# Moving the sums of the output gate from the state-space stage of a two-block kernel into its first output projection

## What was changed

The loads of the gate's weights leave GpSimd's queue and the state-space chunks. SyncE now issues them between the weight loads of O1, 32 loads into three buffers instead of two, one each at beats 11, 12, 14, 15, ... 57 of O1's 64 units. VectorE runs `gate_mac` at the same beats; TensorE sums a quarter (512 columns) at beats 21, 33, 45 and 57 and spreads it three beats later; ScalarE copies it out. Bias and `g_post` are applied to a quarter at a time. The eviction of O1 multiplies by the gate only for the last quarter; the first three are copied as they are and multiplied in place later (`gate_mult`). The squares of T no longer wait for the gate's sums.

```diff
+GATE_BEAT = [11 + 3 * n // 2 for n in range(32)]
+GSUM_BEAT = [GATE_BEAT[8 * q + 7] for q in range(4)]
...
-    GS = at("gate_w", 160, [P, 2, 2, NCOL])
-    GAC = at("gate_sum", 188.5, [P, NCOL])
+    GS = at("gate_w", 168, [P, 3, 2, NCOL])
+    GAC = at("gate_sum", 180, [P, NCOL])
...
+            def gate_load(b):
+
+                for n in range(32):
+                    if GATE_BEAT[n] == b:
+                        if n >= 3:
+                            sp.wait_ge(gate_used, n - 2)
+                        col = 2 * D + (n // 8) * NCOL
+                        sp.dma_start(GS[:, n % 3], w_of["w_ada"][:, 2 * (n % 8):2 * (n % 8) + 2, col:col + NCOL]
+                                     ).then_inc(gate_in[n % 3], 16)
+
             sp.wait_ge(h_turned, 8)
-            sp.dma_start(XR[:], dram["x"][0].rearrange("(t p) d -> p t d", p=P)).then_inc(xr_in, 16)
-            for r in range(1, 4):
-                load("O1", cO + 2 * r, 0, "w_out", r * NCOL, NCOL, kt0=KT)
-                load("O1", cO + 2 * r + 1, 0, "w_out", r * NCOL, NCOL)
+            for j in range(1, 8):
+                if j == 2:
+                    sp.dma_start(XR[:], dram["x"][0].rearrange("(t p) d -> p t d", p=P)).then_inc(xr_in, 16)
+                load("O1", cO + j, 0, "w_out", (j // 2) * NCOL, NCOL, kt0=KT if j % 2 == 0 else 0,
+                     side=lambda u: gate_load(8 * j + u))
...
-            def gate_sum(q, bank):
-
-                pe.wait_ge(gate_used, q * 8 + 8)
-                for k in range(4):
-                    o = nc.tensor.matmul(bank[:, k:k + 1], GAC[:, k * P:(k + 1) * P], con("one")[:, 0:1],
-                                         start=True, stop=True)
-                o.then_inc(gsum_done, 1)
-
-            def ssd_hooks(g, q=None, free=None):
-                hk = {0: lambda: ssd_cb(g), 1: lambda: (ssd_off(g, 1), ssd_rows(g, 0)), 2: lambda: ssd_rows(g, 1),
+            def ssd_hooks(g):
+                return {0: lambda: ssd_cb(g), 1: lambda: (ssd_off(g, 1), ssd_rows(g, 0)), 2: lambda: ssd_rows(g, 1),
                       3: lambda: (ssd_y(g, 0), ssd_rows(g, 2)), 4: lambda: (ssd_y(g, 1), ssd_rows(g, 3)),
                       5: lambda: ssd_y(g, 2), 6: lambda: ssd_y(g, 3)}
-                if q is not None:
-                    hk[4] = lambda: (ssd_y(g, 1), ssd_rows(g, 3), pe.wait_ge(acc_free[3], free), gate_sum(q, ACC[3]))
-                return hk
...
+            def gate_sum(q):
+
+                pe.wait_ge(gate_used, q * 8 + 8)
+                if q == 0:
+                    pe.wait_ge(h_lo, 32)
+                for k in range(4):
+                    o = nc.tensor.matmul(SB[q][:, k:k + 1], GAC[:, k * P:(k + 1) * P], con("one")[:, 0:1],
+                                         start=True, stop=True)
+                o.then_inc(gsum_done, 1)
+
             def gate_rows(b):
 
-                pe.wait_ge(y_ok, 8)
-                pe.wait_ge(mod_ok, 5)
+                pe.wait_ge(mod_ok, 5 + b)
...
+            def gate_beats(j):
+
+                def beat(b):
+                    for q in range(4):
+                        if b == GSUM_BEAT[q]:
+                            gate_sum(q)
+                        if b == GSUM_BEAT[q] + 3:
+                            gate_rows(q)
+                return {u: (lambda u=u: beat(8 * j + u)) for u in range(UPC)}
+
+            chunk("S", cS + 2, 2, hooks={7: lambda: turn_half(T, tn_ok, 2, 0, 0, (y_ok, 8))})
...
-                act.wait_ge(gsum_done, 4)
...
-            def gate_mac(g, par, x):
-
-                n = g * 4 + x
-                dve.wait_ge(gate_in[x % 2], g * 32 + (x // 2 + 1) * 16)
-                if par == 0 and x == 0:
-                    if not (isinstance(g, int) and g == 0):
-                        dve.wait_ge(gsum_done, g // 2 if isinstance(g, int) else gate_q(g))
+            def gate_mac(n):
+
+                dve.wait_ge(gate_in[n % 3], (n // 3 + 1) * 16)
+                if n % 8 == 0:
+                    if n:
+                        dve.wait_ge(gsum_done, n // 8)
                 else:
                     dve.wait_ge(gate_used, n)
                 for kk in range(2):
-                    w, c_ = GS[:, x % 2, kk, :], vec("c", 2 * (4 * par + x) + kk)
-                    if par == 0 and x == 0 and kk == 0:
+                    w, c_ = GS[:, n % 3, kk, :], vec("c", 2 * (n % 8) + kk)
+                    if n % 8 == 0 and kk == 0:
                         seq(dve.tensor_scalar(GAC[:], w, c_, None, ALU.mult))
                         continue
                     o = dve.scalar_tensor_tensor(GAC[:], w, c_, GAC[:], ALU.mult, ALU.add)
                         seq(o)
                 o.then_inc(gate_used, 1)
 
-            def gate_out(q, bank):
+            def gate_col_out(q):
 
                 dve.wait_ge(gsum_done, q + 1)
-                dve.tensor_copy(MOD[:, 5, bass.ds(q * 4, 4)], bank[:, 0:4]).then_inc(gate_col, 1)
-
-            def gate_cols():
-
-                gate_out(3, SB[3])
-                dve.wait_ge(gate_col, 4)
-                seq(dve.tensor_tensor(MOD[:, 5], MOD[:, 5], vec("b_ada", 32, 16), ALU.add))
-                dve.tensor_tensor(MOD[:, 4], MOD[:, 5], vec("g_post", 0, 16), ALU.mult).then_inc(mod_ok, 1)
+                s_ = slice(4 * q, 4 * q + 4)
+                dve.tensor_tensor(MOD[:, 5, s_], SB[q][:, 0:4], vec("b_ada", 32 + 4 * q, 4), ALU.add).then_inc(gate_col, 1)
+                dve.wait_ge(gate_col, q + 1)
+                dve.tensor_tensor(MOD[:, 4, s_], MOD[:, 5, s_], vec("g_post", 4 * q, 4), ALU.mult).then_inc(mod_ok, 1)
+
+            def gate_mult(q):
+
+                dve.wait_ge(gg_ok, q + 1)
+                s_ = slice(q * NCOL, (q + 1) * NCOL)
+                for t in range(NT):
+                    seq(dve.tensor_tensor(O[:, t, s_], O[:, t, s_], GG[:, s_], ALU.mult))
+
+            def gate_beats(j, more={}):
+
+                def beat(s):
+                    if s in more:
+                        more[s]()
+                    for n in range(32):
+                        if GATE_BEAT[n] == 8 * j + s:
+                            gate_mac(n)
+                    for q in range(4):
+                        if GSUM_BEAT[q] + 4 == 8 * j + s:
+                            gate_col_out(q)
+                        if q < 3 and GSUM_BEAT[q] + 9 == 8 * j + s:
+                            gate_mult(q)
+                return {s: (lambda s=s: beat(s)) for s in range(3, 11)}
...
-            def ssd_mid(g, par, q=None):
+            def ssd_mid(g):
                 return {3: lambda: (off_out(g, 0), off_out(g, 1)), 4: H(heads, g, 0), 5: H(heads, g, 1),
-                        6: lambda: (heads(g, 2), None if q is None else gate_out(q, ACC[3])),
-                        7: lambda: (heads(g, 3), gate_mac(g, par, 0)), 8: lambda: (y_sum(g), gate_mac(g, par, 1)),
-                        9: H(gate_mac, g, par, 2), 10: H(gate_mac, g, par, 3)}
+                        6: H(heads, g, 2), 7: H(heads, g, 3), 8: H(y_sum, g)}
...
-                    dve.wait_ge(gg_ok, 4)
                     dve.wait_ge(osq_ok, 2 * r + t + 1)
                     s = slice(r * NCOL, (r + 1) * NCOL)
-                    dve.tensor_tensor(O[:, t, s], ACC[b][:], GG[:, s], ALU.mult).then_inc(o_ok, 1)
+                    if r < 3:
+                        dve.tensor_copy(O[:, t, s], ACC[b][:]).then_inc(o_ok, 1)
+                    else:
+                        dve.wait_ge(gg_ok, 4)
+                        dve.tensor_tensor(O[:, t, s], ACC[b][:], GG[:, s], ALU.mult).then_inc(o_ok, 1)
                     dve.wait_ge(o_ok, 2 * r + t + 1)
                     dve.sem_inc(acc_free[b], 1)
 
             for r in range(4):
                 if r:
-                    split_steps(dve, lo, "O1", cO + 2 * r, 2 * r, {3: lower_bound_start, 5: lower_bound, 7: lower_bound_end}
-                                if r == 1 else {}, nothing)
-                split_steps(dve, lo, "O1", cO + 2 * r + 1, 2 * r + 1, {}, H(o_part, r))
+                    more = {3: lower_bound_start, 5: lower_bound, 7: lower_bound_end} if r == 1 else {}
+                    split_steps(dve, lo, "O1", cO + 2 * r, 2 * r, gate_beats(2 * r, more), nothing)
+                split_steps(dve, lo, "O1", cO + 2 * r + 1, 2 * r + 1, gate_beats(2 * r + 1), H(o_part, r))
...
-            def gate_load(g, par, q):
-
-                for x in range(4):
-                    if not (isinstance(g, int) and 4 * g + x < 2):
-                        pool.wait_ge(gate_used, g * 4 + (x - 1))
-                    col = q * NCOL + 2 * D
-                    pool.dma_start(GS[:, x % 2], w_of["w_ada"][:, 8 * par + 2 * x:8 * par + 2 * x + 2,
-                                                                bass.ds(col if isinstance(q, int) else pool.snap(col), NCOL)]
-                                   ).then_inc(gate_in[x % 2], 16)
-
             group(0, True)
-            pool.wait_ge(ws_turned, 4)
-            gate_load(0, 0, 0)
-            group(1)
-            gate_load(1, 1, 0)
```

(70 more changed lines are left out.)

## What the kernel has to compute

```python
def first_block(x, c, ...):                     # D = 2048, SEQ = 256, all float32
    sc = silu(c)
    shift, scale, gate = split(sc @ w_ada + b_ada, 3)          # w_ada: 2048 x 6144
    hx = rmsnorm(x, g_pre) * (1 + scale) + shift
    zx = hx @ w_in
    ...                                                       # convolution, decays, states
    y_x = ssd_bidir(xh, Bm, Cm, dt, A, h_f, h_b)               # the state-space part, 8 groups
    y_a = rmsnorm(y * silu(z_ssd), g_ssd)
    y_b = rmsnorm(u * sg * silu(z_mlp), g_mlp)
    out = rmsnorm(concat([y_a, y_b]) @ w_out, g_post)          # w_out: 4096 x 2048
    return x + gate[:, None] * out
# second block: an even and an odd layer (two more sets of projections, two kinds of attention)
```

## Baseline

| | |
|---|---|
| time, median of 3 runs | 2146.49 us (2144.42 to 2150.43) |
| time of the profiled execution | 2148.55 us |
| its span in the profile | 2146.8 us |
| TensorE (matmul) busy | 2033.9 us, 95% of the span |
| VectorE busy | 1307.5 us, 61% |
| ScalarE busy | 1101.9 us, 51% |
| GpSimd busy | 108.2 us, 5% |
| chain that ended last | TensorE 81%, VectorE 8%, ScalarE 4%, DMA 2% |
| moved by DMA | 351.99 MB, mean 164 GB/s |

### Profiler output for the unedited kernel

How to read it: one execution, slowest core, us unless ns; L and a number is a source line. 1 busy time by engine, 2 the same in 40 slices (tenths; PEclk the granted TensorE clock), 3 DMA queues, 4 the chain that set the end, 5 groups by cost and what they waited for, 6 DMA issues and landing times.

```text
span 2146.8 us, 28979 instructions
## 1 busy us (share of the span) xinstructions
PE 2033.9 (95%) x10897; PEld 1704.3 (79%) x10897; DVE 1307.5 (61%) x1787; ACT 1101.9 (51%) x1552; POOL 108.2 (5%) x120
## 2 busy tenths in 40 slices
PE   4889999989999999998997999999999999999999
PEld 1537888888888787877886999788887999998887
DVE  4773756677457878865545589856655444444554
ACT  5683432335454454565445666456544466666642
POOL 1000000000011212100000034000000000000000
PEclk7989999999999999999998999999999999999999
DMA  9772322246665656554764445454465655555555
GB/s 317 244 242 89 107 75 82 79 126 218 190 188 160 188 166 187 175 166 142 229 192 149 144 123 160 129 161 125 147 190 152 180 166 167 165 158 158 169 188 163
DMA packets 178588, 351.99 MB, mean 164 GB/s; under 512 B 13592, under 2 KB 15984, under 8 KB 177568
## 3 DMA queue, kind: packets, MB, share of 16 engines
q1 hardware_dynamic: 173168, 332.58, 50.4%
q0 software_dynamic: 5232, 17.70, 2.9%
q10 hardware_dynamic: 64, 0.02, 0.0%
HBM read 348.16 MB, written 2.10 MB: 163 GB/s over the span
## 4 chain that ended last, share of the span: by engine, by line
PE 81%; DVE 8%; ACT 4%; issue 4%; DMA 2%; DVEq 0%; SPq 0%; ACTq 0%; POOL 0%; POOLq 0%
PE acc L589 45%; PE acc L568 12%; PE acc L557 12%; DMA raw_first<-in_w_ada 1%; DVE w_lo L1762 1%; DVE w_lo L1848 1%; PE side L833 1%; PE side L949 1%; DMA gate_w<-in_w_ada 1%; DVE gate_sum L1818 1%; PE side L824 1%; DVE conv L1900 1%; ACT w_hi L1175 1%; PE side L714 1%; PE side L977 1%
## 5 line engine op out<-in xcount | busy, mean ns | idle before, releaser
L1762 DVE TENSOR_TENSOR w_lo<-raw,w_hi 128x1024 fp32r<-128x1024 f32 (+2 forms) x552 | 671.5, 1221 | 560.7 <-ACT w_hi L1146 553.1
L1146 ACT CAST w_hi<-raw 128x1024 fp32r<-128x1024 f32 (+2 forms) x552 | 565.5, 1031 | 548.0 <-PE acc L589 380.4
L589 PE MATMUL acc<-w_hi,h_hi 128*128 128x512 f32 (+1 forms) x1312 | 524.8, 400 | 7.8 <-DVE w_lo L1762 7.8
L589 PE MATMUL acc<-w_hi,h_lo 128*128 128x512 f32 (+1 forms) x1312 | 511.0, 389 | 0.0
L589 PE MATMUL acc<-w_lo,h_hi 128*128 128x512 f32 (+1 forms) x1312 | 510.0, 389 | 0.0
L589 PEld LDWEIGHTS acc<-w_hi,h_hi 128*128 128x128 f32 x1312 | 248.5, 189 | 56.5 <-DVE w_lo L1762 5.0
L589 PEld LDWEIGHTS acc<-w_hi,h_lo 128*128 128x128 f32 x1312 | 247.7, 189 | 52.5
L589 PEld LDWEIGHTS acc<-w_lo,h_hi 128*128 128x128 f32 x1312 | 248.6, 189 | 46.7
L568 PE MATMUL acc<-h_hi,w_hi 128*128 128x256 f32 x896 | 260.1, 290 | 8.8 <-DVE w_lo L1762 8.6
L568 PE MATMUL acc<-h_hi,w_lo 128*128 128x256 f32 x896 | 255.8, 286 | 0.0
L568 PE MATMUL acc<-h_lo,w_hi 128*128 128x256 f32 x896 | 255.8, 285 | 0.0
(11 more groups left out here) (380 smaller groups left out, 2403.6 us busy)
## 6 DMA issues: line engine op xcount, KB each, us to landing
raw<-in_w_in SPq DMA_DIRECT2D x187, 512.0 KB, 4.1
raw<-in_w_in_odd SPq DMA_DIRECT2D x128, 512.0 KB, 3.7
raw<-in_w_in_even SPq DMA_DIRECT2D x96, 512.0 KB, 3.7
raw<-in_w_out SPq DMA_DIRECT2D x64, 512.0 KB, 4.7
raw_first<-in_w_ada SPq DMA_DIRECT2D x49, 512.0 KB, 5.3
gate_w<-in_w_ada POOLq DMA_DIRECT2D x32, 512.0 KB, 4.3
raw<-in_w_out_even SPq DMA_DIRECT2D x32, 512.0 KB, 3.9
raw<-in_w_out_odd SPq DMA_DIRECT2D x32, 512.0 KB, 4.6
```

Of the source, the lines that this page charges most:

```text
L589: o = nc.tensor.matmul(ACC[b][:, 0:n], l, r, start=first and kk == 0 and m == 0, stop=last and kk == 1 and m == 2)
L1146: act.copy(WHI[:, u % 4, :, 0:n], RAW[:, u % 4, :, 0:n]).then_inc(hi_ready, 1)
L1762: dve.tensor_tensor(WLO[:, u % 4, :, 0:n], RAW[:, u % 4, :, 0:n], WHI[:, u % 4, :, 0:n].bitcast(F32), ALU.subtract).then_inc(lo_ready, 1)
```

## On the chip

Faster: a run takes 1.3% less time than it did.

The kernel after takes 2118.2 us (2117.04 to 2122.36, 4 runs) where the kernel before takes 2146.35 us (2144.42 to 2150.43, 4 runs): a ratio of 0.987, with a 95% interval from 0.985 to 0.9889, which is 24 to 32 us. That is faster, by 28.2 us where 12 us were forecast.

What follows compares the result with a forecast made beforehand. TensorE was taken to bound the kernel, idle only in small pieces where the change acts. From 2146.5 us, 14 us of removed waits were subtracted and 2 us of cost in O1 added: 2134.5 us, range 2128 to 2144 us.

Steps and rivals of the forecast that it cites:

- That the wait for `y_tmp` would go: State-space chunks: TensorE's 13.3 us of waits for VectorE to read the product of states and group fall to 1 to 3.
- That the wait for the last sum would go, 3.0 us: State-space chunks: TensorE's 3.0 us wait for the last gate sum vanishes.
- The sum of the gain, "13 to 15 us": State-space chunks: the shorter wait for VectorE's reading and the vanished wait for the last sum together gain 13 to 15 us.
- The loads: O1: the gate's loads raise traffic from 192 to 325 GB/s and should fit, 1 to 3 us lost at x's reload.
- What O1 would pay, 1 to 3 us: O1: 1 to 3 us lost where the reload of x meets the first gate loads.
- The estimate of 325 GB/s: O1: 192 GB/s of loads plus 133 GB/s for 32 gate loads of 0.524 MB in some 126 us.
- some 39 of 44: O1: VectorE's busy time rises from 22 to about 39 of 44 us, dense but without a wait for TensorE.
- The strongest way to the other side, weights queued behind the gate's loads: Nothing overlaps: 46 us on TensorE's path, 2179 us; mild form costs 5 to 10 us. Slower by over 0.3%: chance 0.04.

## Afterwards

### Why the time fell, and why twice as far as forecast

The main cause is VectorE's time for the gate's sums at the chunk boundaries of the state-space part. In the kernel before, four calls of two instructions of about 0.75 us stood around each chunk's end, ahead of VectorE's reading (`y_tmp`) of TensorE's product of states and group. TensorE needs the bank that this reading frees, and waited for it 13.3 us in 7 pieces; it waited 3.0 us more for the last sum. With these instructions cut to 8 of their 512 columns, and all loads kept, the waits fell to 1.4 us and the kernel took 2127.7 us beside 2148.6 us. Put back into the changed kernel, with no loads beside them and with ScalarE's squares waiting for the last of them again, they made the wait 12.2 us again and the time 2137.1 us, about 17 us more than the changed kernel. The second cause is the loads of the gate's weights, which stood in the same part: left out alone, they gave 9.3 us.

- **That the wait for `y_tmp` would go**: right. The forecast kept 1 to 3 us of it; nothing stayed. It was also worth more than its row: by the spacing of TensorE's matmul starts the products behind these waits took 29.1 us and then 13.9 us, 15.2 us less, where the view of the waits says 13.3.
- **That the wait for the last sum would go, 3.0 us**: right.
- **The sum of the gain, "13 to 15 us"**: this is the step that failed. It took two rows of the waits for all that the gate's work cost. The changed stretches, from the first state-space group through the first output projection (O1), became 25.2 us shorter (532.5 to 507.3 us, two profiles each). In the state-space part of the first pair of profiles, 32.1 us shorter, the terms are 15.2 us behind `y_tmp`, 3.1 us at the last sum, 2.2 us at the products on the group's copy, 7.4 us of TensorE's own work that moved, and 4.2 us that are left over for other matmuls, which ran partly at the lower clock before.
- **The loads**: the forecast looked at their traffic in O1, and gave no worth to their leaving the state-space part. With the loads alone left out, and VectorE's sums at full width, the kernel took 2139.3 us instead of 2148.6 us. GpSimd issued them between its copies for the next group, and VectorE waited 5.0 us for them to land. In that run TensorE's wait for these copies (1.4 us) was gone, the two other waits were 2.2 us shorter, and no fall of the clock was left in this part. How the 9.3 us divide between the queue, the landing and the clock was not separated.
- **The clock**: the forecast held the clock fixed. In the first profile of the kernel before TensorE was granted 1.2 GHz instead of 2.4 for 3.4 us each from 752.8, 824.5 and 926.9 us, every time behind a gap; its second profile has 13.6 us at the lower clock in this part, and the changed kernel none, in both profiles. That is up to 5.1 us, or 6.8 us in the second, as an estimate from half the clock. That the gaps caused the falls is argued from their order, and not shown: gaps of up to 2.1 us stayed without one when the loads were left out, one of 2.4 us in the kernel before did too, a gap of 1.0 us had one when the sums were cut, and a gap of 2.1 us at the same place of the changed kernel had a fall behind it in one profile and none in the other. What decides it stayed open.
- **What O1 would pay, 1 to 3 us**: too high, it paid nothing. O1's stretch became 7.4 us longer in the mean of two profiles, and TensorE's own moved work takes 7.7 us of it. The estimate of 325 GB/s was near: 339 GB/s over 45 us, a DMA share of 0.96. VectorE was busy 37.4 of 45 us where some 39 of 44 were forecast. ScalarE waited 23.7 us for weights, and TensorE shows no new wait. The kernel before with the sums cut to 8 columns and the loads left out took 2120.9 us, the changed kernel on the same chip 2120.4 us: VectorE's and the DMA's part of the work costs as little in O1 as if it were not done.
- **The strongest way to the other side, weights queued behind the gate's loads**: it did not happen, with the DMA nearly full for 45 us.
- **The rest of the 28 us**, about 3 us, lies outside the changed stretches. Ahead of the state-space part the first profile of after was 3.7 us shorter, and that is scatter: a second profile of before was 5.7 us shorter there than the first. In the second block it was 3.9 us shorter; a second profile of after was as long as before there, with 26.3 instead of 15.6 us at the lower clock. Five profiles of the kernel before and of kernels made from it show only the longer form, so whether the change makes the shorter one more frequent stays open.

Of the 13 us between the forecast's 12 us and the 25.2 us of the changed stretches, the full waits make 4.3 us (18.3 instead of 14), the products on the group's copy 2.2 us, the other matmuls 4.2 us and the absent cost in O1 2 us. Not tried: the loads alone moved from GpSimd to another queue within the state-space part.

### What to carry to other kernels

A wait that a profile puts down to one engine need not be all that the work behind it costs: here two such rows had 16.3 us, and taking the work away gave 25.2 us. Where that work has loads, issues and copies on other engines, price each of them, and look at the granted clock behind each gap. Work with slack goes where its engine and the DMA have room and a buffer of some units stands between them and TensorE; there a DMA share of 0.96 and a VectorE busy 83% of the time (37.4 of 45 us) cost nothing. When two profiles are compared, cut them at events that both have, and take a second profile of each, before a cause is sought for the total; here a quarter of the difference between the first two (7.6 of 30.6 us) lay outside the stretches that the change is aimed at.

### What the runs showed of the hardware

- A subtraction of 128x1024 on VectorE took 2.56 us instead of 1.22 while GpSimd copied, cast and multiplied in SBUF.
- In the first profile of the kernel before, the granted clock fell to 0.50 for 3.4 us each behind three gaps of 2.1 to 3.0 us of a TensorE that was otherwise busy, and not behind five others of 1.0 to 2.4 us. Length alone does not decide it: the same gap of 2.1 us in two profiles of the changed kernel had a fall behind it in one alone. From the first transpose of `x_n`, behind O1, to its end the changed kernel had 15.6 us at the lower clock in one execution and 26.3 us in another, with 4 us between the lengths of that stretch (968.0 and 971.7 us).
- DMA moved 339 GB/s over 45 us, with 402 GB/s in one slice of 3.6 us, without a new wait of TensorE.
